# Row norm of the second layer computed in the first layer's output projection

**Profiler page.** How to read it: one execution, slowest core, us unless ns; L and a number is a source line. 1 busy time by engine, 2 the same in 40 slices (tenths; PEclk the granted TensorE clock), 3 DMA queues, 4 the chain that set the end, 5 groups by cost and what they waited for, 6 DMA issues and landing times. The chain is left out here.

```text
span 3768.5 us, 42746 instructions
## 1 busy us (share of the span) xinstructions
PE 3343.0 (89%) x17029; PEld 2700.8 (72%) x17029; DVE 1806.8 (48%) x2326; ACT 1456.8 (39%) x2200; POOL 679.4 (18%) x446
## 2 busy tenths in 40 slices
PE   6989998999999699794999997699978895998889
PEld 3767775776777577573778875688867684877767
DVE  3355875433433244647888885524233433342333
ACT  4222222443334244433777774411155304113531
POOL 2100010111111244202555453200010002000000
PEclk8999999999999899896999998799999996999989
DMA  5425564000000231427999995311030023113002
GB/s 183 116 97 192 166 196 150 28 24 25 31 25 17 93 72 55 151 84 269 379 380 379 390 381 181 125 51 34 23 112 8 26 92 107 54 46 107 7 18 84
DMA packets 247536, 467.29 MB, mean 124 GB/s; under 512 B 25327, under 2 KB 136944, under 8 KB 247340
## 3 DMA queue, kind: packets, MB, share of 16 engines
q1 hardware_dynamic: 232904, 410.88, 31.8%
q0 software_dynamic: 14112, 53.51, 4.3%
q10 hardware_dynamic: 324, 0.15, 0.0%
HBM read 406.12 MB, written 51.03 MB: 121 GB/s over the span
## 5 line engine op out<-in xcount | busy, mean ns | idle before, releaser
L2358 DVE TENSOR_TENSOR exp_wl<-wts_raw,exp_wh 128x2048 fp32r<-128x2048 f32 x144 | 393.8, 2769 | 105.8 <-ACT exp_wh L2318 105.8
L2318 ACT ACTIVATE exp_wh<-wts_raw 128x2048 fp32r<-128x2048 f32 x192 | 368.1, 1919 | 195.6 <-PE exp_gate L2247 63.7
L2660 PE MATMUL pr_ps<-l_h_high,pr_wh 128*128 128x512 f32 (+1 forms) x896 | 336.1, 375 | 20.2 <-DVE pr_wl L2799 20.2
L2661 PE MATMUL pr_ps<-l_h_low,pr_wh 128*128 128x512 f32 (+1 forms) x896 | 331.1, 370 | 0.0
L2662 PE MATMUL pr_ps<-l_h_high,pr_wl 128*128 128x512 f32 (+1 forms) x896 | 330.2, 369 | 0.0
L726 PE MATMUL in_ps<-iw_h_high,in_wh 128*128 128x512 f32 (+1 forms) x696 | 274.7, 395 | 14.0 <-DVE in_wl L904 14.0
L2216 POOL TENSOR_TENSOR exp_wl<-wts_raw,exp_wh 128x2048 fp32r<-128x2048 f32 x48 | 229.1, 4774 | 264.7 <-ACT exp_wh L2318 264.7
L727 PE MATMUL in_ps<-iw_h_low,in_wh 128*128 128x512 f32 (+1 forms) x696 | 264.3, 380 | 0.0
L728 PE MATMUL in_ps<-iw_h_high,in_wl 128*128 128x512 f32 (+1 forms) x696 | 263.9, 379 | 0.0
L2799 DVE TENSOR_TENSOR pr_wl<-pw_raw,pr_wh 128x512 fp32r<-128x512 f32 x88 | 60.1, 691 | 358.2 <-ACT pr_wh L2721 356.8
L2660 PEld LDWEIGHTS pr_ps<-l_h_high,pr_wh 128*128 128x128 f32 x896 | 170.4, 190 | 51.4 <-DVE pr_wl L2799 20.6
(11 more groups left out here) (512 smaller groups left out, 7491.9 us busy)
## 6 DMA issues: line engine op xcount, KB each, us to landing
wts_raw<-in_w_e_gate SPq DMA_DIRECT2D x64, 1024.0 KB, 9.4
wts_raw<-in_w_e_up SPq DMA_DIRECT2D x64, 1024.0 KB, 8.6
wts_raw<-in_w_e_down SPq DMA_DIRECT2D x64, 1024.0 KB, 7.5
in_mw<-in_w_mod SPq DMA_DIRECT2D x80, 512.0 KB, 4.5
pw_raw<-in_w_in SPq DMA_DIRECT2D x88, 256.0 KB, 2.9
iw_raw<-in_w_in SPq DMA_DIRECT2D x74, 256.0 KB, 4.6
mod_w<-in_w_mod SPq DMA_DIRECT2D x4, 2048.0 KB, 11.9
wo_w<-in_w_out SPq DMA_DIRECT2D x2, 4096.0 KB, 21.2
```

What stands on the lines that cost most here:

```text
L2318: act.activation(wh[:, m % RING], raw[:, m % RAW_RING], ACT.Copy).then_inc(high, 1)
L2358: dve.tensor_tensor(wl[:, m % RING], raw[:, m % RAW_RING], wh[:, m % RING].bitcast(F32), ALU.subtract).then_inc(low, 1)
L2660: nc.tensor.matmul(out, wh[:, slot, k, :], hi, start=h == 0 and k == 0, stop=False)
L2661: nc.tensor.matmul(out, wh[:, slot, k, :], lw, start=False, stop=False)
```

**Timings so far.**

| what | value |
|---|---|
| median of three runs | 3771.22 us (3770.9 to 3771.94) |
| the profiled execution, its own time | 3770.24 us |
| its span in the profile | 3768.5 us |
| TensorE busy, mean granted clock | 3343.0 us (89%), 0.942 |
| VectorE, ScalarE, GpSimd busy | 1806.8, 1456.8, 679.4 us |
| output projection of the first layer, 2990 to 3107 us | TensorE busy 111.4, VectorE 43.3, ScalarE 19.0 us of 117 us; granted clock 0.96 |
| norm stage of the second layer, 3116 to 3154 us | TensorE busy 14.2, ScalarE 28.9, VectorE 16.5, GpSimd 14.1 us of 38 us; granted clock 0.54 |
| one round of statistics (variance, root, reciprocal) in the norm stage, start of variance to start of scaling | 3152.18 to 3152.99 us |
| DMA in the norm stage | 421 GB/s from 3118 to 3122 us, nothing after 3134 us |

**Task.**

```python
def _rmsnorm(x, g):
    xf = x.astype(jnp.float32)
    y = xf * lax.rsqrt(jnp.mean(xf * xf, axis=-1, keepdims=True) + EPS)
    return (y * g.astype(jnp.float32)).astype(x.dtype)

def _layer(x, xc, ...):
    ...
    h = _rmsnorm(x, norm_g) * (1.0 + scale[:, None]) + shift[:, None]
    hc = _rmsnorm(xc, norm_g) * (1.0 + scale_c) + shift_c
    parts = _split_cols(h @ w_in)
    ...
    out = jnp.concatenate([o_f, o_att, o_c, o_p], axis=-1) @ w_out
    x_new = x + gate[:, None] * out
    ...
        xc = xc + gate_c * out_c
    return x_new, xc
```

**Modification.** The first layer's `project_out` gets a second output, `g.xn`. Behind each tile's residual sum ScalarE squares the finished rows with a row total, VectorE and ScalarE make the reciprocal root, ScalarE copies the rows scaled by it, and GpSimd's queue stores them to `g.xn`. On ScalarE and VectorE the norm of tile n-1 stands behind the work of tile n. The context rows are no longer stored unscaled (`xcb` goes); the latent rows are stored both ways. The second layer's norm stage loads the scaled rows and keeps the turn, the modulation and the split.

```diff
--- before.py
+++ after.py
@@ -385,16 +385,12 @@
         x = ph.sb("x", [P, NT, D])[:] if scratch is None else \
             scratch[:, 0:NT * D].rearrange("p (t n) -> p t n", n=D)
         y = None if low is None else scratch[:, NT * D:(NT + 2) * D].rearrange("p (j k n) -> p j k n", j=2, k=KD)
-        junk = ph.sb("junk", [P, 2, D])
-        total, var, root, inv = (ph.sb(n, [P, NT]) for n in ("total", "var", "root", "inv"))
         gain = ph.sb("gain", [P, 2, KD])
         SLOTS, ACT_K = 4, 4
         tp = ph.ps("tp", [P, SLOTS, 2, BANK])
         x_in = [ph.sem(f"x_in{n}") for n in range(len(pairs))]
-        names = ("gain_done", "squared", "var_done", "root_done", "inv_done", "xn_done", "turned", "out_a", "out_b",
-                 "high_done", "low_done")
-        gain_done, squared, var_done, root_done, inv_done, xn_done, turned, out_a, out_b, high_done, low_done = (
-            ph.sem(n) for n in names)
+        names = ("gain_done", "turned", "out_a", "out_b", "high_done", "low_done")
+        gain_done, turned, out_a, out_b, high_done, low_done = (ph.sem(n) for n in names)
 
         def target(n, k):
 
@@ -412,20 +408,8 @@
 
             @block.scalar
             def _(act):
-                def squares(m):
-                    act.wait_ge(x_in[m], 16)
-                    for n in (2 * m, 2 * m + 1):
-                        ins = act.activation(junk[:, n % 2], x[:, n, :], ACT.Square, accum_out=total[:, n:n + 1])
-                    ins.then_inc(squared, 1)
-                    act.wait_ge(var_done, m + 1)
-                    act.activation(root[:, 2 * m:2 * m + 2], var[:, 2 * m:2 * m + 2], ACT.Sqrt).then_inc(root_done, 1)
-
-                if not normed:
-                    squares(0)
                 act.wait_ge(gain_done, 2)
                 for m in range(len(pairs)):
-                    if m + 1 < len(pairs) and not normed:
-                        squares(m + 1)
                     for n in (2 * m, 2 * m + 1):
                         s = tiles[n][0]
                         act.wait_ge(turned, n + 1)
@@ -452,25 +436,11 @@
 
             @block.vector
             def _(dve):
-                def scale_rows(m):
-                    dve.wait_ge(squared, m + 1)
-                    pair = slice(2 * m, 2 * m + 2)
-                    dve.tensor_scalar(var[:, pair], total[:, pair], 1.0 / D, EPS, ALU.mult, ALU.add).then_inc(var_done, 1)
-                    dve.wait_ge(root_done, m + 1)
-                    dve.reciprocal(inv[:, pair], root[:, pair]).then_inc(inv_done, 1)
-                    dve.wait_ge(inv_done, m + 1)
-                    for n in (2 * m, 2 * m + 1):
-                        dve.tensor_scalar(x[:, n, :], x[:, n, :], inv[:, n:n + 1], None, ALU.mult).then_inc(xn_done, 1)
-
                 for s in range(2):
                     dve.scalar_tensor_tensor(gain[:, s, :], mod[:, s, at_scale:at_scale + KD], 1.0, norm,
                                              ALU.add, ALU.mult).then_inc(gain_done, 1)
                 dve.wait_ge(gain_done, 2)
-                if not normed:
-                    scale_rows(0)
                 for m in range(len(pairs)):
-                    if m + 1 < len(pairs) and not normed:
-                        scale_rows(m + 1)
                     for n in (2 * m, 2 * m + 1):
                         s = tiles[n][0]
                         dve.wait_ge(turned, n + 1)
@@ -485,8 +455,8 @@
             @block.tensor
             def _(pe):
                 for n in range(len(tiles)):
-                    if not normed:
-                        pe.wait_ge(xn_done, n + 1)
+                    if not normed and n % 2 == 0:
+                        pe.wait_ge(x_in[n // 2], 16)
                     if n >= SLOTS:
                         pe.wait_ge(out_a, n - SLOTS + 1)
                         pe.wait_ge(out_b, n - SLOTS + 1)
@@ -3361,7 +3331,7 @@
                         leave(j, 0, P, A[:, 0, 2 * j * P:(2 * j + 1) * P], odd_c, A[:, 3, 0:4], 3)
 
 
-def project_out(nc, g, l, jobs):
+def project_out(nc, g, l, jobs, normed=None):
 
     io = g.io
     with Phase(nc, f"po{l}") as ph:
@@ -3372,13 +3342,22 @@
         gate = ph.sb("gate", [P, 2, D])
         x = ph.sb("x", [P, 2, D])
         y = ph.sb("y", [P, 2, D])
+        xn, junk = ph.sb("xn", [P, 2, D]), ph.sb("junk", [P, 2, D])
+        total, var, root, inv = (ph.sb(n, [P, NT]) for n in ("total", "var", "root", "inv"))
         acc = ph.ps("acc", [P, 2, 2, BANK])
         loaded = ph.sem("loaded")
         x_in = [ph.sem(f"x_in{j}") for j in range(2)]
         stored = [ph.sem(f"stored{j}") for j in range(2)]
+        xn_out = [ph.sem(f"xn_out{j}") for j in range(2)]
+        squared, var_done, root_done, inv_done, xn_done = (ph.sem(n) for n in ("squared", "var_done", "root_done", "inv_done", "xn_done"))
         multiplied, y_done, out_done = ph.sem("multiplied"), ph.sem("y_done"), ph.sem("out_done")
-        tiles = [(src[t * P:(t + 1) * P, :], dst[t * P:(t + 1) * P, :], s, col + t * P)
+        tiles = [(src[t * P:(t + 1) * P, :], None if dst is None else dst[t * P:(t + 1) * P, :], s, col + t * P)
                  for src, dst, s, col, n in jobs for t in range(n)]
+
+        def kept(n, j):
+
+            return sum(tiles[i][1] is not None for i in range(j, n, 2))
+
         with nc.Block() as block:
             @block.sync
             def _(sp):
@@ -3392,11 +3371,17 @@
 
             @block.gpsimd
             def _(pool):
-                for n, (_, dst, _, _) in enumerate(tiles):
-                    pool.wait_ge(out_done, n + 1)
-                    pool.dma_start(dst, y[:, n % 2, :]).then_inc(stored[n % 2], 16)
+                for n, (_, dst, _, col) in enumerate(tiles):
+                    if dst is not None:
+                        pool.wait_ge(out_done, n + 1)
+                        pool.dma_start(dst, y[:, n % 2, :]).then_inc(stored[n % 2], 16)
+                    if normed is not None:
+                        pool.wait_ge(xn_done, n + 1)
+                        pool.dma_start(normed[col:col + P, :], xn[:, n % 2, :]).then_inc(xn_out[n % 2], 16)
                 for j in range(2):
-                    pool.wait_ge(stored[j], 8 * len(tiles))
+                    pool.wait_ge(stored[j], 16 * kept(len(tiles), j))
+                    if normed is not None:
+                        pool.wait_ge(xn_out[j], 8 * len(tiles))
 
             @block.tensor
             def _(pe):
@@ -3423,8 +3408,22 @@
                     act.activation(wh[:, k], w[:, k], ACT.Copy).then_inc(w_high, 1)
                     if k == 0:
                         tile_high(1)
+                def rows_normed(n):
+                    act.wait_ge(out_done, n + 1)
+                    act.activation(junk[:, n % 2], y[:, n % 2, :], ACT.Square, accum_out=total[:, n:n + 1]).then_inc(squared, 1)
+                    act.wait_ge(var_done, n + 1)
+                    act.activation(root[:, n:n + 1], var[:, n:n + 1], ACT.Sqrt).then_inc(root_done, 1)
+                    if n >= 2:
+                        act.wait_ge(xn_out[n % 2], 16 * (n // 2))
+                    act.wait_ge(inv_done, n + 1)
+                    act.activation(xn[:, n % 2, :], y[:, n % 2, :], ACT.Copy, scale=inv[:, n:n + 1]).then_inc(xn_done, 1)
+
                 for n in range(len(tiles)):
                     tile_high(n + 2)
+                    if normed is not None and n:
+                        rows_normed(n - 1)
+                if normed is not None:
+                    rows_normed(len(tiles) - 1)
 
             @block.vector
             def _(dve):
@@ -3437,6 +3436,12 @@
                             dve.tensor_tensor(ol[:, n % 2, at], g.o_halves[h][:, :, col:col + P], oh[:, n % 2, at].bitcast(F32),
                                               ALU.subtract).then_inc(o_low, 1)
 
+                def scales(n):
+                    dve.wait_ge(squared, n + 1)
+                    dve.tensor_scalar(var[:, n:n + 1], total[:, n:n + 1], 1.0 / D, EPS, ALU.mult, ALU.add).then_inc(var_done, 1)
+                    dve.wait_ge(root_done, n + 1)
+                    dve.reciprocal(inv[:, n:n + 1], root[:, n:n + 1]).then_inc(inv_done, 1)
+
                 tile_low(0)
                 for k in range(KD):
                     dve.wait_ge(w_high, k + 1)
@@ -3447,14 +3452,20 @@
                 for n, (_, _, s, _) in enumerate(tiles):
                     j = n % 2
                     dve.wait_ge(multiplied, n + 1)
-                    if n >= 2:
-                        dve.wait_ge(stored[j], 16 * (n // 2))
+                    if kept(n, j):
+                        dve.wait_ge(stored[j], 16 * kept(n, j))
+                    if normed is not None and n >= 2:
+                        dve.wait_ge(xn_done, n - 1)
                     dve.tensor_tensor(y[:, j, :], acc[:, j].rearrange("p c n -> p (c n)"), gate[:, s, :],
                                       ALU.mult).then_inc(y_done, 1)
                     tile_low(n + 2)
```

(12 more changed lines are left out.)

**Outcome.** The kernel needs nearly the same time, 0.32% less.

| | before | after |
|---|---|---|
| median of seven runs | 3771.22 us (3766.44 to 3778.28) | 3758.58 us (3754.86 to 3764.22) |
| ratio after to before | | 0.9968, 95% interval 0.9957 to 0.998 |
| span of the profiled execution | 3768.5 us | 3753.6 us |
| last gate product of the projection | 3106.26 us | 3102.37 us |
| last store of the projection issued | 3109.11 us | 3109.85 us |

The kernel became 0.32% faster, 12.6 us by the medians. The two profiles reach the last gate product (the multiplication of the last tile by the gate) 3.89 us apart, and they are already 3.89 us apart at the first tile's gate product (3008.42 and 3004.53 us), ahead of the first piece of added norm work. So the seam is measured from the last gate product on: to the input projection's first load it took 61.31 us before and takes 49.02 us after, 12.29 us less.

A forecast was written before the change was run, and what follows sets the result against it. The norm stage between the projections, where the big matmuls stand still, was taken to lie on the path that sets the end. Terms: -18 + 4.5 = -13.5 us, giving 3757.7 us, range 3752.5 to 3764.

The forecast's parts named there:

- The shortened stage: Second layer's norm stage: without squares, roots and row scaling, ten tiles at 2.55 us end at about 3149 us, 18 us earlier.
- The forecast start of the first split: Norm stage: first pair lands at 3118.80 us; turning and ScalarE's steps put the first split at about 3123.5 us.
- The hidden work: First layer's output projection: about 4 us ScalarE and 0.4 us VectorE work hide in VectorE's 8.32 us wait per tile.
- The strongest counter-case: Projection: norm work delays the next tile's operand split, TensorE waits 2.8 us in eight tiles; +22 us, 3780 us; slower 0.03.
- The tail: Projection's end: unhidden norm work of the last two tiles moves the last store and the barrier about 4.5 us later.
- TensorE's clock and the doubled stores: A colder or warmer TensorE clock behind the shorter stage, and the doubled stores, may move the time a few us.

**Why the prediction was right, and what its sizes missed.**

The forecast was 13.5 us less, 3757.7 us; measured were 12.6 us less by the medians, 3758.58 us, and 12.29 us less in the seam, the stretch from the last gate product of the first layer's output projection to the first load of the second layer's input projection. The mechanism was the forecast one. That the medians come within 0.9 us of the forecast is partly luck, as the interval of the ratio allows 7.5 to 16.2 us.

**The main cause.** The norm stage stands alone between two barriers, with the large matmuls at rest, so it lies on the path that sets the end. Without squares, roots and row scaling it took 35.08 us from its first load to the end of its last split, instead of 52.71 us: 17.63 us less. With these removed and nothing added in their place the seam took 17.75 us less and the whole kernel 18.3 us less, 3753.97 us against 3772.24 us (ratio 0.9954, 0.9937 to 0.9971), so the stage accounts for the gain.

**The shortened stage, forecast 18 us.** GpSimd takes the rest that rounding leaves off (the split) for two tiles in a row, and the step was to take the spacing of such pairs from the one that nothing had held up, 5.11 us, and to count ten tiles by it. All pairs now keep it: GpSimd begins at 3125.38 and ends at 3150.68 us, 25.3 us for ten tiles, and waits 0.29 us where it waited 4.42. Of the 17.63 us, the closer pairs give 12.35 us (three of the four spacings had been 9.24 us) and the earlier first split 5.28 us. The forecast start of the first split was 9.4 us after the first load and came after 9.8 us: the turning and ScalarE's two steps took about what was forecast, but TensorE got the first rows 5.03 us after the load, where 4.68 us was forecast.

**The hidden work, forecast to cost nothing.** The projection's tiles stay at 10.88 us. The forecast read 8.32 us of VectorE waiting for TensorE into every tile; that is the last one's wait, and the eight tiles between the first and the last waited 7.3 us. It still sufficed: the waits are 6.8 us now (7.2 us once), and 7.83 us before the last gate product. The work to hide was also smaller on ScalarE than the forecast 4 us: 2.6 us a tile, with one table load of 1.28 us besides. The strongest counter-case, operands of the next tile coming late, did not happen. The doubled store did not slow the tiles either.

**The tail, forecast 4.5 us.** This is the term that was mis-sized: the norm of the last two tiles, which nothing hides, was to move the last store and the barrier by 4.5 us, and the stretch from the last gate product to the next stage's first load grew by 5.37 us. The last store was issued 4.63 us later, as forecast, and 0.74 us more passed between that store and the next stage's first load (5.75 against 5.01 us). With the norm added to the projection and the old norm stage kept, this leg was 5.89 us; with the old norm work taken out and nothing added, 5.00 us. So it belongs to the added part. The last store's own transfer is not it: it took 2.9 us from issue to landing in each of these four kernels. The extra time passes behind that landing. The projection now has more semaphores (counters on which engines wait) to await and to clear at its end, but no run tried that, so the cause stays open.

**The sum.** -17.63 + 5.37 = -12.26 us; the seam's -12.29 us has 0.03 us more, from the leg behind the last split. With the norm added to the projection and the old norm stage kept, the seam took 4.74 us more and the kernel 3775.92 us against 3772.24 us (ratio 1.0009, 0.9999 to 1.0019), which by itself cannot be told from no change.

**What the prediction did not ask: which removed work mattered.** Counting what each piece adds to ScalarE's queue does not tell it. With VectorE's row scaling alone taken out the stage took 47.1 us, with the statistics (squares, roots and reciprocals) alone taken out 42.4 us, and with both out 35.0 us. The second figure is where a theory fell: it held that the scaling would hide beside ScalarE's and GpSimd's work, and gave 36 us. Two tiles of scaling that began behind a GpSimd split took 4.72 us instead of 1.42 us. The Trainium skill states a rule for such pairs (SBUF — State Buffer, section "Who interferes with whom"): in its two-port modes, which `tensor_scalar` can enter, VectorE also uses a pair of ports that it shares with GpSimd, and "Whoever issues first gets the shared pair for the whole instruction; the other fully blocks". The trace agrees: scaling that began behind a split went from 0.74 to as much as 2.84 us a tile, and a split that began behind 1.41 us of scaling took 3.59 instead of 2.35 us. VectorE's modulation, which reads PSUM, stayed at 0.40 us a block in the same stretch. No run took the ports alone as the only difference, so they are argued as the cause from order and durations and not shown by an experiment. The change avoids the clash, as its scaling is a ScalarE copy of 1.15 us in another phase.

**The rest of the profile.** The profiled execution was 14.9 us shorter, more than the seam. Of that, 3.89 us lie ahead of the projection's first gate product, where none of the added work has run. The last gate product moved between 3102.37 and 3109.10 us over the six kernels measured here; the four without the added work, whose program up to there is the same, alone spread from 3106.26 to 3109.10 us. Behind the seam the kernel after took 1.28 us more (602.21 against 600.93 us), within the 600.9 to 603.9 us of the six traces, so none of the few microseconds that the forecast allowed for TensorE's clock and the doubled stores can be told there. So the seam, not the span, is the measure of this change.

**What to carry to other kernels.**

A stage between two barriers is priced by its own pace: find a pair of instructions in it that nothing held up, take that spacing for all tiles, and check that the loads arrive ahead of it. Work moved under a long stage of another engine was free here for all tiles but the last two, so the price was the chain behind the last gate product and a slightly longer end of the phase, 5.4 us for 17.6 us won. When the effect is 0.3% of the time and single runs spread as much, read the seam between two events of the trace rather than the span.

**What the runs showed of the hardware.**

VectorE's row scaling and GpSimd's split of the same size slow each other when they overlap. With the statistics taken out of the norm stage, 0.74 us of scaling rose to as much as 2.84 us, and the pair of scalings ended 0.5 us behind the pair of splits that had begun ahead of it. In the kernel before, the two never overlapped, because GpSimd stood idle, for 4.42 us ahead of three of the five pairs, while the next rows were normed and turned. So its profile showed nothing of it: every pair of scalings there took 1.42 us.
